# Setting turned keys, values, states and squares of a merged GLA/HGRN2 decoder step apart by a rule, with the last batch's turned keys later

**Profile.** One profiled execution on the slowest core, in us unless ns is written; L12 is line 12 of the kernel. 1 busy time (PEld: TensorE's weight loads), 2 busy tenths in 40 slices (PEclk: granted clock), 3 DMA queues, 4 the chain that ended last, 5 costly groups with the idle time before them and its releaser, 6 DMA issues.

```text
span 1203.8 us, 15626 instructions; the slowest of 8 cores (1190.3 to 1203.8 us)
## 1 busy us (share of the span) xinstructions
PE 1048.8 (87%) x6234; PEld 797.9 (66%) x6234; DVE 905.1 (75%) x927; ACT 762.1 (63%) x730; POOL 108.6 (9%) x144
## 2 busy tenths in 40 slices
PE   5989999999999999999999986797777777677775
PEld 4977867887788888888888864464444444344443
DVE  5679447955789689689779886787877778777776
ACT  6686446755666567576566575676666666656664
POOL 1012101110011211202202100000000000000000
PEclk9989889999999999999999998999999999988989
DMA  9778666988889889979979988999999999999995
GB/s 279 261 238 258 204 226 229 310 272 264 280 265 300 284 260 317 296 244 296 292 252 280 301 274 296 309 337 335 336 335 335 335 333 326 340 321 336 331 334 182
DMA packets 52024, 349.25 MB, mean 290 GB/s; under 512 B 6114, under 2 KB 6515, under 8 KB 11504
## 3 DMA queue, kind: packets, MB, share of 16 engines
q1 hardware_dynamic: 48960, 338.24, 85.6%
q0 software_dynamic: 2992, 10.01, 2.4%
HBM read 341.61 MB, written 6.62 MB: 289 GB/s over the span
## 4 chain that ended last, share of the span: by engine, by line
PE 45%; DMA 24%; DVE 16%; ACT 9%; issue 5%; POOL 1%; SPq 0%; DVEq 0%; ACTq 0%
DMA raw<-weights 24%; DVE w_lo L1155 11%; ACT w_hi L910 7%; PE acc L672 7%; PE acc L673 7%; PE acc L674 7%; PE acc L695 6%; PE acc L696 6%; PE outs L649 4%; PE scored L649 3%; PE sums L649 2%; PE folded L649 1%; POOL tots L593 1%; POOL k L581 1%; DVE suffix L1185 1%
## 5 line engine op out<-in xcount | busy, mean ns | idle before, releaser
L1155 DVE TENSOR_TENSOR w_lo<-raw,w_hi 128x2048 fp32r<-128x2048 f32 x316 | 726.6, 2305 | 206.3 <-ACT w_hi L910 203.6
L910 ACT ACTIVATE w_hi<-raw 128x2048 fp32r<-128x2048 f32 x316 | 603.4, 1912 | 208.2 <-DMA raw<-weights 159.1
L672 PE MATMUL acc<-a_parts,w_hi 128*128 128x264 f32 x880 | 254.6, 289 | 2.2 <-DVE w_lo L1155 2.2
L673 PE MATMUL acc<-a_parts,w_hi 128*128 128x264 f32 x880 | 250.8, 285 | 0.0
L674 PE MATMUL acc<-a_parts,w_lo 128*128 128x264 f32 x880 | 250.3, 284 | 0.0
L695 PE MATMUL acc<-w_hi,own_h 128*80 128x512 f32 x416 | 171.6, 412 | 10.4 <-DVE w_lo L1155 6.8
L695 PE MATMUL acc<-w_hi,own_a 128*80 128x512 f32 x320 | 131.6, 411 | 49.9 <-DVE w_lo L1155 47.2
L672 PEld LDWEIGHTS acc<-a_parts,w_hi 128*128 128x128 f32 x880 | 167.3, 190 | 9.7 <-DVE w_lo L1155 5.6
L673 PEld LDWEIGHTS acc<-a_parts,w_hi 128*128 128x128 f32 x880 | 167.3, 190 | 0.8
L696 PE MATMUL acc<-w_lo,own_h 128*80 128x512 f32 x416 | 167.3, 402 | 0.0
L674 PEld LDWEIGHTS acc<-a_parts,w_lo 128*128 128x128 f32 x880 | 166.4, 189 | 0.0
(11 more groups left out here) (225 smaller groups left out, 982.1 us busy)
## 6 DMA issues: line engine op xcount, KB each, us to landing
raw<-weights SPq DMA_DIRECT2D x316, 1024.0 KB, 7.8
raw<-weights SPq DMA_DIRECT2D x12, 256.0 KB, 7.3
work<-x_t SPq DMA_DIRECT2D x4, 528.0 KB, 9.8
st<-state_gla POOLq DMA_DIRECT2D x4, 512.0 KB, 7.9
gla_prompt<-ps POOLq DMA_DIRECT2D x8, 256.0 KB, 3.6
gla_sample<-st POOLq DMA_DIRECT2D x4, 512.0 KB, 4.1
st<-state_hgrn POOLq DMA_DIRECT2D x4, 256.0 KB, 5.6
hgrn_prompt<-ps POOLq DMA_DIRECT2D x4, 256.0 KB, 3.8
```

The source lines that it names most:

```text
L672: pe.matmul(sums, hi[:, cols], a_hi[:, kt, :], start=kt == 0, stop=False)
L673: pe.matmul(sums, hi[:, cols], a_lo[:, kt, :], start=False, stop=False)
L910: act.activation(w_hi[:, i % PART_N, :], raw_of(i), ACT.Copy).then_inc(hi_made, 1)
L1155: dve.tensor_tensor(w_lo[:, i % PART_N, :], raw_of(i), w_hi[:, i % PART_N, :].bitcast(F32), ALU.subtract).then_inc(lo_made, 1)
```

**Starting point.**

| | before |
|---|---|
| median of two runs, us | 1228.13 |
| lowest and highest, us | 1215.17, 1241.09 |
| the profiled execution's own time, us | 1205.67 |
| its span, slowest core (cores: 1190.3 to 1203.8), us | 1203.8 |
| TensorE matmul busy | 1048.8 us, 87% |
| VectorE busy | 905.1 us, 75% |
| ScalarE busy | 762.1 us, 63% |
| GpSimd busy | 108.6 us, 9% |
| mean DMA rate | 290 GB/s |

**Task.**

```python
qa, ka, va, gates = ...                      # from h = rmsnorm(x) @ w_in, h has 2048 columns
o_a, s_a = chunked_gated_linear_attention(qa, ka, va, log_ga, s_gla)   # 4 heads, 256 x 512
o_a = rmsnorm(o_a, gla_norm) * silu(r_a)
f = lb + (1 - lb) * sigmoid(f_b)
o_b, s_b = chunked_gated_linear_attention(silu(q_b), 1 - f, i_b, log(f), s_hg)  # 16 heads, 128 x 128
o_b = rmsnorm(o_b, hg_norm) * silu(r_b)
merged = sigmoid(m_a) * (o_a @ w_branch_a) + sigmoid(m_b) * (o_b @ w_branch_b)
x = x + merged @ w_out
hid = square(relu(rmsnorm(x, norm_mlp) @ w_up))
x = x + hid @ w_down                         # w_up 2048 x 8192
# the recurrence of one chunk, per head:
#   o = (q exp(a)) S + masked_scores(q, k, a) v
#   S = S exp(a_last) + (k exp(a_last - a))^T v
```

**Change tried.** The stages of turned keys, turned values, states and squares get their quarters by a rule: `apart` moves a stage on until no other one of its list lies within two quarters, except that a neighbour is allowed where a whole key or value quarter lies between them. Turned values have one list; turned keys, states and squares, which write the bank W, another. The last batch's turned keys start at `("WB", 0, 2)`, and with them its state is laid later. Squares, guess and head follow the placed squares. The second half of branch B goes block by block (2, 3 of block 0, then of block 1, and so on), where three blocks went in step before. Waits on the last turned key become waits on the key of the same tile, and the sample state's decay gets a buffer of its own with two slots, so that `totals` no longer waits for the previous batch's state.

```diff
--- before.py
+++ after.py
@@ -67,6 +67,10 @@
          ("decay", (10,)))
 KEYS_AT = 10
 
+GAP = 2
+
+LAST_TURN = "WB", 0, 2
+
 IN_PIECES = 3
 
 
@@ -105,8 +109,7 @@
         out += late
 
 
-    out += [("WB", c, 2) for c in range(ACC_N)] + [("WB", c, 3) for c in range(ACC_N)]
-    out += [("WB", ACC_N, 2), ("WB", ACC_N, 3)]
+    out += [("WB", c, q) for c in range(NC) for q in (2, 3)]
     for kind, blocks in (("WO", NC), ("UP", FF // CW)):
         out += [(kind, c, q) for q in range(3) for c in range(ACC_N)]
         for c in range(ACC_N):
@@ -190,12 +193,23 @@
     def turned_at(self, b):
         return self.levels_at(b) + 6 + heads_of(b)
 
+    def apart(self, quarter, used):
+
+        def whole(n):
+            return n < self.n and self.order_of[n][0] in "KV"
+
+        while any(abs(n - quarter) < GAP and not (n == quarter - 1 and whole(quarter))
+                  and not (n == quarter + 1 and whole(n)) for n in used):
+            quarter += 1
+        used.append(quarter)
+        return quarter
+
     def place(self):
 
         for name, quarters in GATES:
             for half, quarter in enumerate(quarters):
                 self.at(quarter, name, half)
-        turned, head_made = KEYS_AT + 1, 0
+        turned, head_made, sums_used, turns_used = KEYS_AT + 2, 0, [], []
         for kind, n in self.items:
             quarters = self.quarters_of(kind, n)
             e = quarters[-1]
@@ -210,26 +224,28 @@
                     self.at(first + step, "levels", n, step)
                 for u in range(heads_of(n)):
                     self.at(first + 5 + u, "scores", n, u)
+                at = self.at_quarter[LAST_TURN] if n == BATCHES - 1 else self.turned_at(n)
                 for j in range(4):
-                    self.at(self.turned_at(n) + j, "turn_k", n, j)
+                    self.at(self.apart(at, sums_used), "turn_k", n, j)
+                k_turned = sums_used[-1]
             elif kind == "V":
                 scores = self.levels_at(batch_of(n)) + 5 + heads_of(batch_of(n))
                 for j in range(4):
                     self.at(quarters[j], "values", n, j)
-                    turn = max(quarters[j] + 4, turned)
+                    turn = self.apart(max(quarters[j] + 4, turned), turns_used)
                     self.at(turn, "turn_v", n, j)
 
                     done = max(turn + 1, scores, head_made if j == 3 else 0)
                     self.at(done, "out", n, j)
-                turned = max(done, self.turned_at(batch_of(n)) + 3)
-                for j in range(2 if n < HA else 1):
-                    self.at(turned, "state", n, j)
-                    turned += 1
                 if n < HA:
                     self.at(done + 1, "adds", n)
-                for stage, late in zip(("squares", "guess", "head", "head_hi", "head_lo"), (2, 3, 3, 5, 6)):
-                    self.at(done + late, stage, n)
-                head_made = done + 6
+                squared = done + 2 if n == 0 else self.apart(done + 2, sums_used)
+                for stage, late in zip(("squares", "guess", "head", "head_hi", "head_lo"), (0, 1, 1, 3, 4)):
+                    self.at(squared + late, stage, n)
+                head_made = squared + 4
+                for j in range(2 if n < HA else 1):
+                    turned = self.apart(max(done, k_turned + GAP), sums_used) + 1
+                    self.at(turned - 1, "state", n, j)
             else:
                 if kind == "WB":
                     self.at(quarters[1], "z", "PB", n)
@@ -366,6 +382,7 @@
         q_raw, qver = q_all[:, 0, :, :], q_all[:, 1:, :, :]
         x_squares[2] = q_all[:, :, :, :].rearrange("p a b c -> p (a b c)")[:, 0:4 * T].rearrange("p (a b) -> p a b", b=T)
         tots = sb("tots", [P, 4, OWN])
+        sample_decay = sb("sample_decay", [P, 2, 4])
         sc_lv = sb("sc_lv", [OWN, SC_N, OWN])
         sc_pre = sb("sc_pre", [P, 4, 2, OWN_P])
         sc_own = sb("sc_own", [OWN, 4, OWN])
@@ -584,9 +601,6 @@
             def totals(b):
 
                 src = own_g(b)
-                if b > 0:
-
-                    was_read(pool, "W", last_state(last_unit(b - 1)))
                 for at, n in ((0, 20), (20, 10), (30, 5), (35, 2), (37, 1)):
                     pairs = src[:, :, 0:2 * n].rearrange("p j (n h) -> p j n h", h=2)
                     dst = tots[:, :, at:at + n]
@@ -601,6 +615,10 @@
                 was_filled(pool, "S", ("scores", b, heads_of(b) - 1))
                 for j in range(4):
                     pool.tensor_scalar(k[:, j, 0:PRE], k[:, j, 0:PRE], tots[:, j, 37:38], 1.0, ALU.mult, ALU.mult)
+                if b > 1:
+
+                    was_read(pool, "W", last_state(last_unit(b - 2)))
+                pool.tensor_copy(sample_decay[:, b % 2, :], tots[:, :, 34])
                 pool.tensor_copy(k[:, :, PRE:NPR], kver[:, LEVELS - 1, :, 0:OWN_P])
                 pool.tensor_copy(k[:, :, NPR:T], kver[:, 2, :, OWN_P:OWN]).then_inc(khat_made, 1)
 
@@ -916,7 +934,7 @@
                 no, _ = ST.bank["K", b, j]
                 if b > 0:
 
-                    was_filled(act, "W", last_turn_k(b - 1))
+                    was_filled(act, "W", ("turn_k", b - 1, j))
                 act.activation(k[:, j, :], acc[no][:, 0:T], ACT.Copy).then_inc(acc_free[no], 1)
 
             def keys(b, j):
@@ -1159,7 +1177,6 @@
                 if b < GLA_B:
                     return
                 dve.wait_ge(mm_done, i + 1)
-                was_filled(dve, "W", last_turn_k(b - 1))
                 no, _ = ST.bank["K", b, j]
                 dve.tensor_tensor(g_all[:, j, :], acc[no][:, 0:T], rstd_neg[:], ALU.mult).then_inc(acc_free[no], 1)
 
@@ -1174,6 +1191,7 @@
                     dve.tensor_tensor(k[:, j, :], k[:, j, :], rstd_neg[:], ALU.mult)
                 else:
 
+                    was_filled(dve, "W", ("turn_k", b - 1, j))
                     dve.wait_ge(sigmoid_made, 4 * (b - GLA_B) + j + 1)
                     g, t = g_all[:, j, :], 4 * (b - GLA_B) + j
                     me.link(dve.tensor_scalar(g, g, one_lb[:, t:t + 1], lb[:, t:t + 1], ALU.mult, ALU.add))
@@ -1242,12 +1260,12 @@
                 if u < HA:
                     s = st[:, u % 2, j, :]
                     tile = 2 * (u % 2) + j
-                    dve.scalar_tensor_tensor(out=s, in0=s, scalar=tots[:, tile, 34:35], in1=W[:, :], op0=ALU.mult,
+                    dve.scalar_tensor_tensor(out=s, in0=s, scalar=sample_decay[:, batch_of(u) % 2, tile:tile + 1], in1=W[:, :], op0=ALU.mult,
                                              op1=ALU.add).then_inc(free["W"], 1)
                 else:
                     for v in range(4):
                         s = st[:, u % 2, 0, v * P:(v + 1) * P]
-                        ins = dve.scalar_tensor_tensor(out=s, in0=s, scalar=tots[:, v, 34:35],
+                        ins = dve.scalar_tensor_tensor(out=s, in0=s, scalar=sample_decay[:, batch_of(u) % 2, v:v + 1],
                                                        in1=W[:, v * P:(v + 1) * P], op0=ALU.mult, op1=ALU.add)
                     ins.then_inc(free["W"], 1)
```

**After the run.** The kernel now needs 1.1% less time.

| | before | after |
|---|---|---|
| median, us (runs) | 1207.98 (16) | 1195.89 (17) |
| lowest, us | 1204.35 | 1191.09 |
| profiled execution's own time, us | 1205.67 | 1197.82 |
| its span, slowest core (all cores), us | 1203.8 (1190.3 to 1203.8) | 1196.0 (1184.3 to 1196.0) |
| TensorE matmul busy, us | 1048.8 | 1037.7 |

The changed kernel takes 0.9893 of the time of the kernel before, 95% interval 0.9858 to 0.9927: about 13 us less. The medians are over all runs, while the ratio compares only executions in which no die ran behind at a lower clock. With 16 runs instead of two the kernel before has a median of 1207.98 us; the 1228.13 us of the two early runs held one at 1241.09 us.

The account below looks back on a forecast made before the run. Until about 700 us TensorE sets the pace; behind that DMA, ScalarE and VectorE feed it. Savings of 1.5 + 2.5 + 2.5, about 6 us or 0.5%, gave a forecast of 1220 us, range 1201 to 1238 us.

Parts of the forecast that it names:

- The step on the spacing: Turns, squares and states before about 700 us: setting them two quarters apart frees almost nothing, 1 to 2 us.
- The step on the work that moves: Last batch's turned keys and state: nearly 5 us of TensorE work leave the TensorE-bound part, half comes back.
- The step on the block order: Branch B's second half: accumulators get two more quarters until reuse; of 5.4 us waited on z, 2 to 3 go.
- The way to the other side: Last head needed two quarters sooner while spacing delays its squares: TensorE waits, splits late, 10 to 15 us more, about 1241 us.

**Why the prediction was wrong.**

**The size of the effect and the level.** It forecast 1220 us, about 0.5% less than before, in a range from 1201 to 1238 us; measured were 1195.89 us and 1.07% less (0.73% to 1.42%). The direction was right, but partly by luck: of the three terms that made up its 6.5 us, one hardly exists, one named the wrong wait, and one was a quarter of what came. The absolute time missed mainly by the level, which was taken from two runs with a median of 1228.13 us, although the profiled execution of the kernel before took 1205.67 us (16 runs have a median of 1207.98 us); besides, the gain was sized at half.

**The main cause.** The gain comes from two places: about 6 us from taking apart the crowd of turns, outs and states in the first units (alone it took 0.995 of the time, 0.9919 to 0.9981), and 5 to 6 us from the block order in branch B's second half, through a wait of ScalarE (alone 0.9959, 0.991 to 1.0008, which by itself includes no gain; its trace shows 5.6 us won over 20 weight quarters there). Together they make up 11 to 12 of the measured 12 to 13 us.

**The step on the spacing** (that it frees 1 to 2 us, as TensorE hardly waits for a bank before 700 us) failed. With the rule for the first two units alone, and with it the decay's own buffer and the waits by tile, the kernel before took some 6 us less. Three turned values of unit 1 stood behind one quarter there, each waiting for ScalarE to empty the one bank T; with them, turned keys, states and outs crowded eleven quarters. The wait itself was read rightly: TensorE was idle for 1.68 us between 150 and 200 us, on every core. What the step put at nothing is what else the crowd does. ScalarE stood for 7.4 us before one small copy, with the weight splits behind it. And on seven of eight cores the clock fell to its lower level of 1.2 GHz between 150 and 200 us, on core 0 for part of 170 to 180 us (mean 0.66), which costs about 3.5 us of the 50 us (0.07 of them); in the changed kernel, and with the rule for the first units alone, no core has this fall. Of the 6 to 7 us that stay, 1.7 us of idle time and 3.5 us of clock are 5.2 us; the rest has no name. The core of the kernel before that kept its clock lost only 0 to 2.8 us to the cores of the changed kernel by the 50th weight quarter, the others 4 to 11 us. Behind its idle time core 0 was busy for more than 8 us before its clock fell, within a row of small products, so what in the crowd sets the fall off stays open. The Trainium skill, page "TensorE: Matmul & The Clock Gate", Part 1 on the clock gate, says that the throttled clock is the default and that activity releases it; this trace agrees only in part, since the fall is absent on all cores of the kernels without idle gaps there, but one core with the same 1.68 us of gaps kept its clock. The prediction took a stretch at 300 to 400 us, where TensorE was busy for all of 100 us at full clock, for the whole first part; from 120 to 180 us the page before shows VectorE, and so the splits, at 4 tenths.

**The step on the work that moves** (four turned keys and a state, nearly 5 us of TensorE work leave the part it bounds, half comes back) failed. With these stages put back to their old quarters the changed kernel took 0.9904 of the time before, against 0.9893 with them late, and over the 30 weight quarters around the transition it gained 5.5 us against 6.4 us. The lateness is worth about 1 us here, where the prediction had 2.5. What was moved came due 10 to 15 quarters later. Why nearly all of it is paid again there isn't shown.

**The step on the block order** (2 to 3 us, since each accumulator has two quarters longer until it is reused) named the right stage and the wrong wait. Only block 0's accumulator got two quarters more, block 1's got one and block 2's none, and the 5.4 us that TensorE waits for z are still 5.3 us after the change. The copies of z from three blocks that end in neighbouring quarters all go to one buffer, so each waits for the fold of the block ahead, which TensorE does only two quarters later. ScalarE makes the high parts in the same order of work, so its 10.8 us of waits hold up the splits, VectorE's low parts and the refill of the four raw buffers: DMA runs at 288 and 305 GB/s in 700 to 800 us where it runs at 322 and 328 after. The block order sets the ends two quarters apart and the waits fall to 2.8 us. With this order alone the lead grew from 3.0 to 8.6 us in 20 quarters, and DMA ran at 322 and 337 GB/s; with the old order and a second place for z it grew from 0.2 to 5.6 us in the same 20. The Trainium skill, same page, section "Architectural detail: the array is 16× 32×32, not 1× 128×128", says under the queue depths that ScalarE's queue is strictly first in, first out; the trace agrees, with no high part made in the 4.42 us before a waiting copy of z.

**The way to the other side** (the last head needed two quarters sooner, 1241 us) didn't come. `head_lo` of the last unit stays at quarter 166, and the quarter `("WB", 0, 3)`, which needs it, is number 169; the spacing did not push the squares back, because the last turned keys, placed from quarter 168 on, leave the quarters around 162 free for them. This may be all that the late turned keys are for: with the rule and early turned keys the program's own placing gives quarter 170 for `head_lo`, behind the quarter that waits for it. The experiment with early turned keys kept them out of the rule, and that order wasn't tried on the chip.

**What stays open.** How the gain of the block order splits between refills that come sooner and the higher clock at 725 to 750 us (a loss of 3.0 to 7.8 us of clock before, none on seven of eight cores after) can't be told from these runs: in the run with a second place for z the loss was still 1.7 to 5.0 us, and 5.9 us were won there. Nor is it shown what share of the early gain belongs to the decay's buffer and the waits by tile, or what in the crowd makes the clock fall.

**What to carry to other kernels.**

Where several engines follow one fixed order, look for waits of the engine that also feeds the bottleneck: a wait of ScalarE for a small fold stood in front of megabytes of weight splits, though TensorE's own list of waits doesn't name it. Set stages that share one buffer as far apart as their reader's stage is late, or give the buffer a second place. And where many small stages meet, don't price the crowd by TensorE's idle time alone: 1.7 us of it came with 3.5 us of lost clock here, so read the granted clock stretch by stretch. Moving 5 us of work from one stage to the next was worth about 1 us.

**What the runs showed of the hardware that was not expected.**

Cores of one execution of one program split into two groups, and the granted clock is what tells them apart. With only the block order changed, cores 0, 2, 5 and 7 had no fall between 150 and 200 us and spans of 1184.9 to 1188.4 us; cores 1, 3, 4 and 6 had one (0.66 over 170 to 180 us on each of them) and 1192.6 to 1195.4 us:

```profile
core 0: 1184.9 us, clock 0.981
core 1: 1193.9 us, clock 0.970
core 2: 1187.7 us, clock 0.981
core 3: 1192.6 us, clock 0.975
core 4: 1195.1 us, clock 0.975
core 5: 1185.6 us, clock 0.982
core 6: 1195.4 us, clock 0.974
core 7: 1188.4 us, clock 0.982
```

The groups differ already before 150 us: the clock from 120 to 140 us was 0.91 on cores 0, 2, 5 and 7, 0.83 on core 1 and 0.74 on cores 3, 4 and 6, so the fall at 170 us is only part of the 4 to 11 us between the spans. Nor is it a matter of the core, as core 6 was the one without the fall in the kernel before, and 0, 2, 5 and 7 each had it there. As the metric is the slowest core, a fall that only some cores have is paid in full; a change that takes it away on all of them gains more than the mean of the cores shows.
